# The row gather of a mixture-of-experts kernel: 112 partitions and 128

### What does this kernel compute?

```python
hn = rmsnorm(h, g_ffn).reshape(B * L, D)              # 320 rows of 1024
_, g_idx = lax.top_k(g_logits, 1)                     # one group of four
e_val, e_idx = lax.top_k(e_sel, 2)                    # two of its eight experts
combine = sum(one_hot(flat, N_EXPERTS) * e_w[..., None])
for e in range(N_EXPERTS):
    h_e = jax.nn.silu(x @ w_eg[e]) * (x @ w_eu[e])
    out = out + combine[:, e:e + 1] * (h_e @ w_ed[e])
```

### What does the change do?

The gather names all 128 partitions of `xg` and of the row numbers `cur`, where it named the first 112 (`ODD_END`). Partitions 112 to 127 have no slots: their row numbers are the 1024 that `row_in` was set to, or, for the first pair, 1024 plus a sum over selections that are zero there. Nothing reads `xg` beyond partition 111 after the gathers.

```diff
             def gather_rows():
 
+
                 nc.gpsimd.indirect_dma_start(
-                    xg[0:ODD_END, :], None, hn_rows,
-                    bass.IndirectOffsetOnAxis(cur[0:ODD_END, 0:1].bitcast(U32), 0),
+                    xg[:, :], None, hn_rows,
+                    bass.IndirectOffsetOnAxis(cur[:, 0:1].bitcast(U32), 0),
                     bounds_check=NT - 1, oob_is_err=False).then_inc(x_gath, 16)
```

### Where does the old version spend its time?

The page is one execution under the profiler, slowest core; times in us unless marked ns, Lnnn a source line. Parts: engine busy times, 40 slices in busy tenths (PEclk is TensorE's granted clock), DMA queues, the critical chain, the costliest instruction groups (busy, mean ns, idle before and its releaser), DMA issues.

```text
span 683.6 us, 9017 instructions
## 1 busy us (share of the span) xinstructions
PE 650.1 (95%) x2861; PEld 451.1 (66%) x2861; DVE 553.5 (81%) x612; ACT 481.6 (70%) x442; POOL 134.0 (20%) x149
## 2 busy tenths in 40 slices
PE   9999998889999999999999999999999999998995
PEld 4567554367677777767777677777777776776342
DVE  3257124788999999999999999999999998998744
ACT  3210202659898989888898988888888797984353
POOL 4000001110141331314132231314122121211000
PEclk9999999999999999999999999999999999999998
DMA  9987914468999999999999999999999999986401
GB/s 295 388 281 310 401 83 153 153 237 312 423 404 429 415 427 419 422 415 411 429 402 430 410 428 409 416 426 398 427 410 427 399 426 408 427 329 253 193 15 61
DMA packets 32062, 237.67 MB, mean 348 GB/s; under 512 B 8652, under 2 KB 9996, under 8 KB 19237
## 3 DMA queue, kind: packets, MB, share of 16 engines
q1 hardware_dynamic: 26589, 231.33, 83.6%
q0 software_dynamic: 4352, 5.08, 2.3%
q10 hardware_dynamic: 1104, 1.05, 0.5%
HBM read 232.02 MB, written 14.17 MB: 360 GB/s over the span
## 4 chain that ended last, share of the span: by engine, by line
PE 73%; DVE 14%; DMA 7%; issue 4%; ACT 2%; DVEq 0%; POOL 0%; SPq 0%; POOLq 0%; ACTq 0%
PE ps L909 16%; PE ps L910 15%; DVE lo L1620 8%; PE ps L924 8%; PE ps L912 7%; DMA ring<-in_w_eg_dram 6%; PE ps L820 5%; PE ps L1019 5%; PE ps L687 3%; PE ps L726 3%; PE ps L733 3%; PE ps L720 3%; DVE yo L1598 2%; PE ps L700 1%; PE ps L856 1%
## 5 line engine op out<-in xcount | busy, mean ns | idle before, releaser
L1147 ACT ACTIVATE hi<-ring 128x2048 fp32r<-128x2048 f32 x192 | 318.9, 1697 | 38.3 <-PE ps L910 15.7
L1620 DVE TENSOR_TENSOR lo<-ring,hi 128x2048 fp32r<-128x2048 f32 (+1 forms) x128 | 256.0, 2019 | 18.6 <-ACT hi L1147 9.5
L909 PE MATMUL ps<-hi,xr 128*128 128x512 f32 x448 | 193.7, 432 | 2.5 <-DVE lo L1620 1.8
L1620 DVE TENSOR_TENSOR lo_third<-ring,hi 128x1536 fp32r<-128x1536 f32 (+1 forms) x64 | 129.2, 2019 | 5.0 <-ACT hi L1147 5.0
L910 PE MATMUL ps<-lo,xr 128*128 128x512 f32 x320 | 126.4, 395 | 0.0
L628 POOL DMA_INDIRECT moe_rows<-yo,cur x30 | 57.6, 1921 | 315.5 <-DVE yo L1598 315.5
L909 PEld LDWEIGHTS ps<-hi,xr 128*128 128x128 f32 x448 | 84.7, 189 | 32.6 <-DVE lo L1620 7.1
L909 PE MATMUL ps<-hi,hr 128*128 128x512 f32 x224 | 91.3, 408 | 12.7 <-DVE lo L1620 9.0
L1156 ACT ACTIVATE gu<-ps 128x512 f32<-128x512 f32 x64 | 70.2, 1098 | 18.2 <-PE ps L912 18.2
L924 PEld LDWEIGHTS ps<-fold,gu 128*128 128x128 f32 x512 | 62.0, 192 | 19.3 <-issue 15.2
L910 PEld LDWEIGHTS ps<-lo,xr 128*128 128x128 f32 x320 | 60.9, 190 | 11.9
(11 more groups left out here) (241 smaller groups left out, 655.6 us busy)
## 6 DMA issues: line engine op xcount, KB each, us to landing
ring<-in_w_eu_dram SPq DMA_DIRECT2D x32, 2048.0 KB, 16.3
ring<-in_w_eg_dram SPq DMA_DIRECT2D x32, 2048.0 KB, 15.4
ring<-in_w_ed_dram SPq DMA_DIRECT2D x31, 2048.0 KB, 16.6
ring<-in_w_in_dram SPq DMA_DIRECT2D x2, 2048.0 KB, 18.1
ring<-in_w_out_dram SPq DMA_DIRECT2D x2, 2048.0 KB, 22.3
ring<-in_w_ple_gate_dram SPq DMA_DIRECT2D x2, 2048.0 KB, 12.3
moe_rows<-xg SPq DMA_DIRECT2D x1, 2560.0 KB, 8.6
more_rows<-xg SPq DMA_DIRECT2D x1, 2560.0 KB, 15.4
```

Source lines behind the costliest of these rows:

```text
L909: mm(out, parts, hi(u)[:, cut], start=begin, stop=False)
L1147: acti(hi(u), ring[:, u // 2, off:off + split(u)], ACT.Copy).then_inc(hi_ready, counted(u, first, last))
L1620: V.tensor_tensor(lo(u), ring[:, u // 2, off:off + split(u)], hi(u).bitcast(F32), ALU.subtract).then_inc(lo_ready, counted(u, first, last))
```

### What were the times without the change?

| | |
|---|---|
| time, median of 3 runs | 683.94 us (683.8 to 685.79) |
| time of the profiled execution | 685.38 us |
| its span | 683.6 us |
| granted TensorE clock, mean | 0.992 |
| TensorE busy | 650.1 us, 95% |
| VectorE busy | 553.5 us, 81% |
| ScalarE busy | 481.6 us, 70% |
| GpSimd busy | 134.0 us, 20% |
| software DMA queue (the indirect DMAs) | 4352 packets, 5.08 MB, 2.3% of 16 engines |

### What was expected?

The prediction took TensorE and VectorE to bound the expert rounds, with later gathers hidden; 683.94 us plus 0 to 0.4 us from the first gather gave about 684.1 us, range 682.8 to 685.8 us.

### Faster or slower?

Run time stayed within half a per cent, down by 0.44%.

The changed kernel took 681.93 us (median of 11 runs, 680.83 to 682.8), the kernel before 684.37 us (11 runs on the same chips, 683.75 to 686.42). The ratio is 0.9956, with a 95% interval of 0.9944 to 0.9967: 0.44% faster, about 3 us.

A forecast was written before the change was run, and what follows sets the result against it.

The forecast's parts named there:

- TensorE and VectorE set the end in the expert rounds: Expert rounds: TensorE and VectorE, which makes the weights' low parts, set the end; GpSimd only delivers the next pair's rows in time.
- the change moves no more data: All 17 gathers: no more data moves, as the 16 added row numbers lie beyond the bound; only descriptor work can grow.
- the gathers but the first are off the path: Sixteen gathers: rows turned 27.4 us after issue in one pair, longest landing 15.4 us, so 12 us are left.
- the added entries are hidden or nearly so: GpSimd in each later pair: growth by 16/112 of 3.17 us is 0.45 us, hidden in 5.8 us before the scatter.
- the first gather might add up to 0.43 us: First gather, on the path for 3.79 us before TensorE starts: adds 0.43 us, or zero if skipped rows cost next to nothing.
- a gain could come only from a more even spread of rows over the DMA engines: On the path it could only shorten the first gather's 3.79 us; chance of over 0.3% faster 0.07.
- The way to the other side: GpSimd's descriptor work, paid every pair, disturbs VectorE or weight stream: 7.6 us at most, a third gives 686.5 us; slower 0.09.

### Why was the prediction wrong?

The prediction was 684.1 us, no change beyond 0.3%; measured were 681.93 us against 684.37 us, 0.44% faster. The main cause of the gain: each row that the gather of 112 partitions wrote lengthened the packets of the weight stream beside it, by 0.30 us of packet time in all, and a row of the gather of 128 partitions does not (0.01 us). The DMA engines have nothing to spare in the expert rounds, so before, the load of an expert's first matrix landed 9 us after its issue at first and 20 us at the end, later than its weights were wanted. ScalarE waited 16.9 us in 22 times for weights, and the last pairs of experts took longer; after, that load lands in 9 to 11 us throughout, and nothing waits for weights there.

- That TensorE and VectorE set the end in the expert rounds: right until about 507 us, where the two kernels stood 0.14 us apart. After that the chain of waits of the kernel before went twice through a weight load (20.75 and 20.95 us), which the prediction had nowhere on the path.
- That the change moves no more data: so it is in the DMA packets (237.67 MB in both), but the HBM read counter rose from 232.02 to 233.14 MB, by exactly 4096 B for each of the 272 added entries. The kernel was faster in spite of it.
- That the gathers but the first are off the path, with 12 us to spare for the rows themselves: right as far as it went. The rows still arrive in time, and in the pair at 254 us GpSimd's instructions are the same to 0.01 us. But it followed only the gather's own result, and asked of each gather when its rows are wanted. What the gather does to the other user of the DMA engines was left out.
- That the added entries are hidden or nearly so: right for this kernel, where the median of the gather's instruction went from 1018 to 1031 ns. They are not free elsewhere: with the gather left at 112 partitions and 16 such entries added to a scatter of each pair, the kernel took 688.47 us against 686.15 us.
- That the first gather might add up to 0.43 us: it did not. It landed in 3.5 us after 3.8, and VectorE's other work, until 133.76 us, then ended the wait.
- That a gain could come only from a more even spread of rows over the DMA engines, and only by shortening the 3.79 us of the first gather: this is the step that failed. It put what the 16 gathers off the path do to the weight stream at nothing, without a reason. In the kernel before they added 11.3 us of packet time each, 0.7 us a pair with 16 engines at work, and its end was worth about 3 us.
- The way to the other side named the weight stream, but with another cause and the wrong sign: GpSimd's work on the descriptors would disturb it, and the change would add to that. What disturbed it was the rows as they were written; that was so already, and the change took it away.

That the harm is in the rows that are written, and that it hangs on how many partitions one gather spans, is shown. With the same 112 partitions and without the rows of 15 of the 16 pairs, packets took 614 ns during the gathers and no load was waited for, though the HBM read counter stood where it did. With two gathers of 48 partitions for each pair, none of them beyond the slots, the kernel took 686.23 us against 686.15 us, no gain at all. With two of 64, which have the partitions of the changed kernel but not in one DMA, it took 693.06 us. That the time is lost through the lead of the loads (how long before its weights are wanted a load is issued), and by no other way that these runs can tell, is shown as well: with one of the six loads of a pair cut by an eighth, the kernel with 112 partitions took 681.27 us and that with 128 took 682.08 us, though with 112 the packets were as slow during the gathers (694 ns).

What was not shown is which DMA engine writes which partition, since the trace does not name the engine of a packet. The Trainium skill, "DMA: Bandwidth & Descriptors", section "The descriptor swizzle", states that in a transfer over 128 partitions every engine writes a set of eight partitions that share one port of SBUF, and that loads issued by hardware queues are split in the same way. If an indirect gather is split by that rule too, the weight loads and the gather of 128 never meet at a port from two engines, and the 0.01 us for a row agrees. A gather split otherwise would send rows through ports that other engines fill with weights; 0.28 to 0.39 us for a row in the kernels with gathers of 112, 48 and 64 partitions fits that, but it stays an inference. Its sizes do not come out either: had the two gathers of 64 been dealt out in order, four partitions to an engine, about half of the rows would have disturbed, and they disturbed more than with 112 partitions (0.39 us for a row against 0.30).

The profile of the kernel before already had part of this: the page has the DMA share at 90% or more in 25 of the 40 slices, one after the other, and the chain had 6% in the weight loads. The two loads of 20.75 and 20.95 us stood only in its last pairs, and the stretch at 250 us, from which the prediction was read, had none.

### What carries over to other kernels?

Where the DMA engines are full, ask of every small DMA (here a gather of some 40 rows a pair) not only when its data is wanted but what it does to the stream beside it: compare the length of the stream's packets inside and outside of it, and follow the stream's landing from the first round to the last, since a climb of 0.8 us a round costs nothing until the lead is gone. When a gather into SBUF runs beside loads over 128 partitions, try it over all 128 in one DMA, even if the last ones are skipped: here that took its effect on the stream from 0.30 to 0.01 us a row. Where the loads had lead to spare it changed nothing.

### What did the runs show of the hardware that was not expected?

- One gather of 128 partitions added 0.01 us of packet time for a row of 4 KB, and the same 128 partitions in two DMAs of 64 added 0.39 us.
- Only writes into SBUF did it in these traces. The scatters, which read 48 partitions of `yo`, left weight packets at a median of 611 to 614 ns in the same trace in which the gathers of rows had them at 660 to 750 ns.
- A skipped entry has a packet of 4 B in the trace, but the HBM counters have a whole row of 4096 B for it: 272 more read with the gather over 128 partitions in place of 112, 272 fewer with two of 48, 240 more written with 16 entries added to a scatter of each pair.
- Skipped entries do not lengthen the stream's packets (614 ns), but 16 of them more in each pair, in a scatter of 64 partitions in place of 48, cost 0.36%. Whether by their own time on the DMA engines or by the shape of that DMA was not tried.
